# Routed experts on one Trainium2 core: the down projection's columns kept in natural order, with reads that step by 8 on TensorE

## The chip, the cores and the metric

The kernel runs on 1 core of one Trainium2 chip (trn2). The metric is the device time of one execution in microseconds. The kernel before takes 1144.38 us, the median of 3 runs (1144.2 to 1145.45).

## The reference, cut to what matters

One block of a streaming encoder: 16 meta tokens before 512 tokens of 1024 channels, a layer norm, a mixer (HGRN2 plus RG-LRU, merged and projected), a second norm, then a mixture of experts, and a last norm. The change touches only the mixture of experts:

```python
D_MODEL, SEQ, N_EXPERTS, TOP_K, D_EXPERT, D_SHARED = 1024, 512, 64, 6, 256, 256

def swiglu(x, w_gate, w_up, w_down):
    return (jax.nn.silu(x @ w_gate) * (x @ w_up)) @ w_down

def moe_ffn(h, router_w, router_bias, we_gate, we_up, we_down, ws_gate, ws_up, ws_down):
    scores = jax.nn.sigmoid(xt @ router_w)
    _, idx = lax.top_k(scores + router_bias, TOP_K)
    wts = s_sel / jnp.sum(s_sel, axis=-1, keepdims=True) * ROUTED_SCALE
    y = routed_experts(xt, idx, wts, we_gate, we_up, we_down) + swiglu(xt, ws_gate, ws_up, ws_down)

h = layer_norm(DEEPNORM_ALPHA * h + ffn, ln2_g, ln2_b)        # the end of the layer
```

Each token goes to 6 of 64 experts. An expert's result, weighted, is added to the rows of its tokens. All is in float32.

## The kernel before, in words

Three stages follow each other. The front (to about 500 us) projects the stream and runs the mixer, head by head. The routing stage (to about 588 us) projects the merged heads out, normalises, scores the experts, builds the tables of who goes where, and computes the shared experts. The expert stage then takes the experts in pairs and ends with the last layer norm. Every input array is laid out on the host before the launch (`layout`, L1723).

**Channels and blocks.** The 1024 channels are split over partitions as channel = 8 * p + k, with p the partition and k the block (KB = 8 blocks of P = 128). The accumulator of the expert stage, `accT[:, k]`, holds block k: on partition p, channel 8p + k, for all 512 tokens. When a row of tokens is turned onto the channels, a block is therefore read with a step of 8 floats (`xg[b][:, k::KB]`, L943).

**Down projections before.** The host permutes the columns of `ws_down` and `w_down` (`turned`, L1753 to L1756), so that the 128 columns of block k lie side by side. The down projection of a pair (`down`, L1542) streams these weights as the moving operand, 512 columns at a time, and gives `Y`: slots on the partitions (4 groups of 32), 1024 permuted columns. ScalarE copies it, weighted, into `y_hi` (rounded to fp32r), and VectorE writes the rest into `y_lo` (L1597, L1650). So a block of `y` is 128 neighbouring columns.

**The scatter** (`scatter`, L1505) adds a pair's results to the accumulator: for each of 8 blocks, both halves of the slots and both parts of y, a matmul with the block of y as the stationary operand (64 rows x 128 columns) and the selection matrix `ST` as the moving one (288 columns), 32 in all. VectorE adds the 8 sums to `accT` (L1635). It works on the pair before the one whose gate and up projections have just run.

**One turn of TensorE** is, in this order: gate and up (L1467, 32 matmuls, two chunks of weights), the next pair's rows turned (L943), its own activations turned (L1478), a look-up of a later pair's tokens (L906), the scatter of the pair before (L1513), down (L1548). There are 35 pairs. SyncE brings the weights, 6 chunks of 1 MB a pair, into a ring of three pairs; a chunk's place is free when the matmuls that read it three pairs earlier are done (`gu_done`, `y_done`).

**The finish** (`finish`, L1481) leaves the last pair's results out of `accT`. For each of four tiles of 128 tokens TensorE turns the 8 blocks of `accT` (L1494) into a pair of PSUM banks, in block order, and adds the last pair with `ST` as the stationary operand and `y_hi` and `y_lo` as the moving one, 512 columns each (L1501). ScalarE then sums and squares (L1612, L1614), VectorE normalises and puts the columns into natural order while it reads (L1694, L1698), and the tile is stored.

**The shared experts** (`shared_down`, L1124) use a block of `ws_dn` as the stationary operand (128 x 128) and the activations of all 512 tokens as the moving one, 2 matmuls a block.

A float32 matmul of the program appears in the trace as two instructions, each with its own load of the stationary operand; one on fp32r operands (y, ST) as one.

Of the kernel before, what the change touches and what calls it, by code (L numbers as in the profile page):

```python
# [18 lines left out]
P = 128  # L19
D = 1024  # L20
KB = D // P
# [18 lines left out]
E = 64  # L40
# [10 lines left out]
CHUNK_W = 2048  # L51
# [24 lines left out]
DOWN_BANK = (4, 5, 2, 3, 6, 7, 4, 5)  # L76
# [883 lines left out]
def out_and_route(nc, block, a, sem, sb, banks, pair, mem, top, raw_at, pairs):  # L960
# [20 lines left out]
    ws_dn = sb_first("ws_dn", [P, 2, D])  # L981
# [48 lines left out]
    aT = sb("shared_aT", [P, 2, T], at=pairs.y_lo_at)  # L1030
# [60 lines left out]
    def _(pe):  # L1091
# [32 lines left out]
        def shared_down(k):  # L1124
            if k == 4:

                pe.wait_ge(sem("tables_read"), 1)
            if k >= 6:
                pe.wait_ge(sem("shared_taken"), k - 5)

            for j in range(2):
                last = pe.matmul(banks[DOWN_BANK[k]][:, :], ws_dn[:, j, k * P:(k + 1) * P], aT[:, j], start=(j == 0), stop=(j == 1))  # L1132
            last.then_inc(sem("shared_done"), 1)

        project(2)
# [15 lines left out]
        for n, of in numbers:  # L1151
            for t, rows in of:
                last = pe.matmul(TOT[:, n * E:(n + 1) * E], ones_b[rows], chosen[rows, t, 0], start=(t == 0),
                                 stop=(t == of[-1][0]))
        for t in range(TT):
            for u in range(t):
                pe.matmul(PO[:, t * E:(t + 1) * E], ones_b[:], chosen[:, u, 0], start=(u == 0), stop=False)
            last = pe.matmul(PO[:, t * E:(t + 1) * E], before_b[:], chosen[:, t, 0], start=(t == 0), stop=True)
        last.then_inc(sem("place_done"), 1)
        for n, of in numbers:  # L1160
            for t, rows in of:
                last = pe.matmul(SM[:, n:n + 1], chosen[rows, t].rearrange("p a e -> p (a e)"), ones_b[rows, 0:1],
                                 start=(t == 0), stop=(t == of[-1][0]))
# [5 lines left out]
        for t in range(TT):  # L1169
            last = pe.transpose(PO[:, t * P:(t + 1) * P], pw[:, t], ident[:])  # L1170
# [4 lines left out]
        for t in range(TT):  # L1175
            o = of_tile(0, t)
# [214 lines left out]
def experts(nc, block, a, sem, mem, pairs, out):  # L1391
    ident, accT = mem["ident"], mem["accT"]
    GU, XT, Y, SUM, AT = pairs.GU, pairs.XT, pairs.Y, pairs.SUM, pairs.AT
# [10 lines left out]
    act_s, act_a, aT, y_hi, y_lo, ST = pairs.act_s, pairs.act_a, pairs.aT, pairs.y_hi, pairs.y_lo, pairs.ST  # L1404
# [46 lines left out]
    @block.tensor  # L1451
    def _(pe):
        def weights(b, c, turn):

            pe.wait_ge(sem(raw_here(b, c)), 16 * PAIR * turn + 16 * PAIR)
            return [chunk_at(mem, b, s, c) for s in both]

        def gate_up(p, b, turn, first=False):
            if not first:

                pe.wait_ge(sem("sum_free"), ADDS * p)
            for c in range(2):
                pe.wait_ge(sem("xgT_ready"), 2 * p + c + 1)
                w = weights(b, c, turn)
                for k in range(KB // 2):
                    for s in both:
                        last = pe.matmul(GU[half[s], :], xgT[:, (KB // 2) * c + k, half[s]],  # L1467
                                         w[s][:, k * 2 * F:(k + 1) * 2 * F],
                                         start=(c == 0 and k == 0), stop=(c == 1 and k == KB // 2 - 1))
                last.then_inc(sem("gu_done"), 1)  # L1470

        def turn_a(p):

            pe.wait_ge(sem("act_ready"), p + 1)
            for j in range(2):

                to = AT[:, j * P:(j + 1) * P].rearrange("p (h u s) -> p u h s", u=PAIR, h=2)
                last = pe.transpose(to, act_a[:, j * P:(j + 1) * P], ident[:])  # L1478
            last.then_inc(sem("at_done"), 1)

        def finish(p, b):  # L1481

            pe.wait_ge(sem("sum_free"), ADDS * p)

            pe.wait_ge(sem("look_free"), p + 3)
            pe.wait_ge(sem("aT_ready"), p)
            pe.wait_ge(sem("xgT_ready"), 2 * p + 2)
            for t in TILES:
                o = [LAST_AT[t][:, m * 512:(m + 1) * 512] for m in range(2)]
                rows = slice(t * P, (t + 1) * P)  # L1490
                for k in range(KB):
                    if t == TT - 1 and k == 0:
                        pe.wait_ge(sem("y_ready"), 2 * p)
                    pe.matmul(o[k // 4][:, k % 4 * P:(k % 4 + 1) * P], accT[:, k, rows], ident[:], start=(k % 4 == 0),  # L1494
                              stop=False, skip_group_check=True)
                if t == 0:
                    pe.wait_ge(sem("ST_ready"), p)
                    pe.wait_ge(sem("y_ready"), 2 * p)
                for m in range(2):
                    for part in (y_hi, y_lo):  # L1500
                        last = pe.matmul(o[m], ST[b][:, rows], part[:, m * 512:(m + 1) * 512], start=False,  # L1501
                                         stop=(part is y_lo), skip_group_check=True)
                last.then_inc(sem("tile_done"), 1)

        def scatter(p, b):  # L1505

            pe.wait_ge(sem("ST_ready"), p)
            pe.wait_ge(sem("y_ready"), 2 * p)
            def add_in(g, turn):
                for part in (y_hi, y_lo):  # L1510
                    for i in range(2):
                        of, cols = SIDES[(turn + i) % 2]
                        last = pe.matmul(SUM[g + i][:, cols], part[of, (g + i) * P:(g + i + 1) * P], ST[b][of, cols],  # L1513
                                         start=(turn == 0 and part is y_hi), stop=(turn == 1 and part is y_lo),
                                         skip_group_check=True)
                return last

            def first_half(g):
                if g == SHARED:

                    pe.wait_ge(sem("look_free"), p + THIRDS + 1)
                    pe.wait_ge(sem("xgT_ready"), 2 * p + 4)
                if g == LAST:

                    pe.wait_ge(sem("aT_ready"), p + 1)
                add_in(g, 0).then_inc(sem("half_done"), 1)

            def second_half(g):

                pe.wait_ge(sem("half_done"), HALVES * p - HALVES + g // 2 + 1)  # L1530
                add_in(g, 1).then_inc(sem("sum_done"), 2)

            first_half(0)
            first_half(2)
            second_half(0)
            first_half(4)
            second_half(2)
            first_half(6)
            second_half(4)
            second_half(6)  # L1540

        def down(p, b, turn):  # L1542
            w = weights(b, 2, turn)
            for m in range(2):
                for j in range(2):
                    for n in range(2 * PAIR):
                        rows = slice(n * HALF, (n + 1) * HALF)
                        last = pe.matmul(Y[m][rows, :], aT[:, j, rows],  # L1548
                                         w[n % PAIR][:, j * D + m * 512:j * D + (m + 1) * 512],
                                         start=(j == 0), stop=(j == 1), tile_position=(0, n * HALF))  # L1550
                last.then_inc(sem("y_done"), 1)

        pe.wait_ge(sem("look_free"), THIRDS)
        gate_up(0, 0, 0, True)
        pairs.turn_x(pe, 1, 16)
        turn_a(0)

        pe.wait_ge(sem("aT_ready"), 1)

        pe.wait_ge(sem("shared_taken"), KB)
        pairs.look_up(pe, 3, 0)
        down(0, 0, 0)

        def one(p, b, turn, next_here):
            gate_up(p, b, turn)

            pe.wait_ge(sem("sum_free"), ADDS * p)
            pairs.turn_x(pe, (b + 1) % THIRDS, next_here)
            turn_a(p)  # L1570
            pairs.look_up(pe, p + 3, b)
            scatter(p, (b + 2) % THIRDS)

            pe.wait_ge(sem("sum_free"), ADDS * p + 2)

            down(p, b, turn)

        one(1, 1, 0, 16)
        n_rounds = pairs.rounds(pe)
        with pe.Fori(0, n_rounds) as q:  # L1580
            for h in range(THIRDS):
                b = (h + 2) % THIRDS
                one(THIRDS * q + h + 2, b, q + (h > 0), 16 * q + 32)
        finish(THIRDS * n_rounds + 2, 1)

    @block.scalar
# [136 lines left out]
def layout(i):  # L1723

    w = {}
# [24 lines left out]
    w["router_w"] = i["router_w"][0].reshape(P, KB, E)  # L1750
    w["router_bias"] = i["router_bias"]
    w["ws_gate_up"] = np.concatenate([i["ws_gate"][0], i["ws_up"][0]], axis=1).reshape(P, KB, 2 * F)
    turned = np.arange(D).reshape(P, KB).T.reshape(D)  # L1753
    w["ws_down"] = i["ws_down"][0][:, turned].reshape(2, P, D).transpose(1, 0, 2)
    w["w_gate_up"] = np.concatenate([i["we_gate"][0], i["we_up"][0]], axis=2).reshape(E, P, 2, CHUNK_W)
    w["w_down"] = i["we_down"][0][:, :, turned].reshape(E, 2, P, D).transpose(0, 2, 1, 3).reshape(E, P, CHUNK_W)  # L1756
    n = np.arange(P)
    w["before"] = (n[:, None] < n[None]).astype(np.float32)
    w["before2"] = w["before"] * (n[:, None] // E == n[None] // E).astype(np.float32)
# [24 lines left out]
```

## Time and profile before

| | |
|---|---|
| median of 3 runs | 1144.38 us (1144.2 to 1145.45) |
| profiled execution, its own time | 1144.38 us |
| its span | 1142.5 us |
| mean granted TensorE clock | 0.994 |
| PE busy | 1091.0 us (95%), 7764 matmuls |
| PEld (loads of stationary operands) | 705.8 us (62%), 7764 |
| DVE, ACT, POOL busy | 723.6, 445.4, 209.8 us |
| DMA | 286.73 MB, mean 251 GB/s |

Times are of one execution, from the hardware profiler. PE is TensorE's matmuls, PEld its loads of stationary operands, which overlap the matmuls; DVE is VectorE, ACT ScalarE, POOL GpSimd, SP SyncE. L12 is line 12 of the kernel. A matmul's start is recorded and its end is modelled, so matmuls overlap in the trace, and their spacing says more than their length. In the page's slices the span is cut into 40 equal parts of 28.6 us. After a "<-" stand what is read: for a matmul first the moving operand, then the stationary one.

### The profile page before, as it was taken

How to read it: one execution, taken by the hardware profiler on the slowest of the kernel's cores; microseconds unless marked ns; L12 is line 12 of the kernel's file. 1: busy time of each engine (PE TensorE's matmuls, PEld its weight loads, DVE VectorE, ACT ScalarE, POOL GpSimd, SP SyncE). 2: the span in 40 equal slices, each digit the busy share in tenths (PEclk: the TensorE clock that was granted, in tenths of full speed). 3: DMA queues.
4: the chain of work that ended last, by engine and by line, in shares of the span. 5: the costliest groups of instructions: out<-in, count | busy, mean ns of one | idle time of the engine just before them, and what ended most of it. 6: DMA issues, size and time to landing. Idle time of an engine off the chain costs nothing.

```text
span 1142.5 us, 20707 instructions
## 1 busy us (share of the span) xinstructions
PE 1091.0 (95%) x7764; PEld 705.8 (62%) x7764; DVE 723.6 (63%) x1302; ACT 445.4 (39%) x696; POOL 209.8 (18%) x119
## 2 busy tenths in 40 slices
PE   5999999999999999999999999999999999999996
PEld 4889888888888888656444444444444443444444
DVE  8858585858585868685735555555555445554556
ACT  6766665766666656502012222211222111221215
POOL 1433333424243424400010000000000000000000
PEclk9999999999999999999999999999999999999998
DMA  6121212122121303149389999999999999999972
GB/s 242 42 111 42 112 46 108 56 99 78 75 96 59 118 35 134 52 177 374 142 317 419 420 418 421 421 419 421 421 421 419 420 415 418 414 416 417 415 328 80
DMA packets 48324, 286.73 MB, mean 251 GB/s; under 512 B 8994, under 2 KB 10530, under 8 KB 16528
## 3 DMA queue, kind: packets, MB, share of 16 engines
q1 hardware_dynamic: 43088, 272.98, 58.7%
q0 software_dynamic: 5184, 12.98, 2.9%
q8 instruction: 43, 0.70, 0.2%
q14 instruction: 9, 0.07, 0.0%
HBM read 287.64 MB, written 4.19 MB: 255 GB/s over the span
## 4 chain that ended last, share of the span: by engine, by line
SPq 24%; PE 24%; DMA 3%; issue 2%; DVE 2%; ACT 1%; DVEq 0%
SPq L827 22%; PE pair L1467 8%; PE pair L1548 4%; PE pair L1513 3%; DMA first<-in_w_gate_up 3%; SPq L1438 2%; PE pair L1119 2%; PE pair L1132 1%; PE pair L943 1%; PE pair L194 1%; PE pair L196 1%; DVE raw L1694 0%; ACT first L1614 0%; DVE table L1346 0%; PE pair L1112 0%
## 5 line engine op out<-in xcount | busy, mean ns | idle before, releaser
L403 PE MATMUL pair<-hT,w_parts 128*128 128x264 f32 (+1 forms) x2112 | 379.5, 339 | 1.4 <-DVE hT L674 1.0
L403 PEld LDWEIGHTS pair<-hT,w_parts 128*128 128x128 f32 x2112 | 321.0, 189 | 47.1 <-issue 3.7
L250 POOL TENSOR_TENSOR w_parts<-w_raw,w_parts 128x1024 fp32r<-128x1024 f32 x66 | 162.5, 2464 | 296.5 <-ACT w_parts L244 285.0
L1467 PE MATMUL pair<-raw,xgT 128*64 128x512 f32 x768 | 172.3, 596 | 13.1 <-DMA raw<-in_w_gate_up 10.1
L1635 DVE TENSOR_TENSOR accT<-accT,pair 128x512 f32<-128x512 f32 x272 | 165.5, 680 | 16.2 <-PE pair L1513 16.2
L1467 PEld LDWEIGHTS pair<-raw,xgT 128*64 128x64 f32 x768 | 58.3, 137 | 127.5 <-issue 127.5
L1628 DVE TENSOR_TENSOR act_a<-act_s,pair 128x256 f32<-128x256 f32 x35 | 14.7, 421 | 192.7 <-ACT act_s L1590 192.7
L935 POOL DMA_INDIRECT xg<-h_rows,idx x36 | 35.9, 997 | 525.6 <-DVE idx L929 472.3
L1597 ACT ACTIVATE y_hi<-pair,small 128x512 fp32r<-128x512 f32 x70 | 48.1, 688 | 168.8 <-PE pair L1548 168.8
L1590 ACT ACTIVATE act_s<-pair 128x256 f32<-128x256 f32 x35 | 13.5, 385 | 249.3 <-PE pair L1467 249.3
L1548 PE MATMUL pair<-raw,aT 128*32 128x512 f32 x768 | 87.4, 595 | 0.0
L1467 PE MATMUL pair<-first,xgT 128*64 128x512 f32 x352 | 79.1, 596 | 6.5 <-DMA first<-in_w_gate_up 5.2
L1513 PE MATMUL pair<-ST,y_hi 64*128 64x288 f32 x544 | 81.1, 321 | 0.0
L1513 PE MATMUL pair<-ST,y_lo 64*128 64x288 f32 x544 | 75.0, 291 | 0.0
L244 ACT ACTIVATE w_parts<-w_raw 128x1024 fp32r<-128x1024 f32 x67 | 70.3, 1050 | 0.0
L1467 PEld LDWEIGHTS pair<-first,xgT 128*64 128x64 f32 x352 | 25.5, 137 | 60.4 <-issue 60.4
L1650 DVE SCALAR_TENSOR_TENSOR y_lo<-pair,small,y_hi 128x512 fp32r<-128x512 f32 x70 | 52.3, 747 | 10.9 <-ACT y_hi L1597 10.9
L1513 PEld LDWEIGHTS pair<-ST,y_hi 64*128 64x128 f32 x544 | 51.1, 184 | 2.9
L943 PEld LDWEIGHTS pair<-ident,xg 128*128 128x128 f32 x288 | 35.0, 194 | 28.9 <-issue 28.4
L1548 PEld LDWEIGHTS pair<-raw,aT 128*32 128x32 f32 x768 | 22.5, 109 | 48.3 <-issue 45.4
L741 DVE SCALAR_TENSOR_TENSOR xc<-xr,par,xc 128x528 f32<-128x528 f32 x24 | 51.8, 2159 | 0.6
L1513 PEld LDWEIGHTS pair<-ST,y_lo 64*128 64x128 f32 x544 | 51.5, 185 | 0.0
(304 smaller groups left out, 1336.1 us busy)
## 6 DMA issues: line engine op xcount, KB each, us to landing
raw<-in_w_gate_up SPq DMA_DIRECT2D x96, 1024.0 KB
raw<-in_w_down SPq DMA_DIRECT2D x48, 1024.0 KB
first<-in_w_gate_up SPq DMA_DIRECT2D x44, 1024.0 KB
w_raw<-in_w_in SPq DMA_DIRECT2D x36, 1024.0 KB, 6.6
first<-in_w_down SPq DMA_DIRECT2D x22, 1024.0 KB
xin<-in_x SPq DMA_DIRECT2D x4, 512.0 KB, 5.3
ws_gu<-in_ws_gate_up SPq DMA_DIRECT2D x1, 2048.0 KB, 7.7
h_rows<-acc SPq DMA_DIRECT2D x4, 512.0 KB, 20.3
```

Of the source, the lines that this page charges most:

```text
L244: act.activation(w[:, n % PARTS, 0], w_raw[:, n // 2, n % 2], ACT.Copy).then_inc(sem("w_hi_ready"), 1)
L250: pool.tensor_tensor(w[:, n % PARTS, 1], w_raw[:, n // 2, n % 2], w[:, n % PARTS, 0].bitcast(F32), ALU.subtract).then_inc(sem("w_lo_ready" ...
L403: last = pe.matmul(o, w[:, n % PARTS, pw, k * P:(k + 1) * P], hT[ph][:, k, of], start=(k == 0 and m == 0), stop=(k == KB - 1 and m == 2))
L741: ins = v.scalar_tensor_tensor(xc[:], xr[:, i:i + TA], c(C_W0 + i), xc[:], ALU.mult, ALU.add)
L827: return sp.dma_start(to, src).then_inc(sem(name), 16)
L943: last = pe.transpose(self.by_item(self.XT[k // 4][:, (k % 4) * P:(k % 4 + 1) * P]), self.xg[b][:, k::KB], self.mem["ident"][:])
L1467: last = pe.matmul(GU[half[s], :], xgT[:, (KB // 2) * c + k, half[s]], w[s][:, k * 2 * F:(k + 1) * 2 * F], start=(c == 0 and k == 0), stop ...
L1513: last = pe.matmul(SUM[g + i][:, cols], part[of, (g + i) * P:(g + i + 1) * P], ST[b][of, cols], start=(turn == 0 and part is y_hi), stop=( ...
L1548: last = pe.matmul(Y[m][rows, :], aT[:, j, rows], w[n % PAIR][:, j * D + m * 512:j * D + (m + 1) * 512], start=(j == 0), stop=(j == 1), ti ...
L1597: act.activation(y_hi[:, m * 512:(m + 1) * 512], Y[m], ACT.Copy, scale=w_now)\
L1635: v.tensor_tensor(accT[:, g], accT[:, g], SUM[g], ALU.add).then_inc(sem("sum_free"), 1)
L1650: v.scalar_tensor_tensor(y_lo[:, cols], Y[m], w_now, y_hi[:, cols].bitcast(F32), ALU.mult, ALU.subtract).then_inc(sem("y_ready"), 1)
```

## The change

The host keeps the columns of both down weights in natural order. A block is then every eighth column, so the three readers on TensorE step by 8 floats: the shared down projection and the scatter in their stationary operand, the finish in its moving one. The results that they form are the same as before, element for element. No instruction is added, taken out or put elsewhere; shapes and sizes stay.

```diff
@@ shared_down
             for j in range(2):
-                last = pe.matmul(banks[DOWN_BANK[k]][:, :], ws_dn[:, j, k * P:(k + 1) * P], aT[:, j], start=(j == 0), stop=(j == 1))
+                last = pe.matmul(banks[DOWN_BANK[k]][:, :], ws_dn[:, j, k::KB], aT[:, j], start=(j == 0), stop=(j == 1))
@@ finish
                 for m in range(2):
                     for part in (y_hi, y_lo):
-                        last = pe.matmul(o[m], ST[b][:, rows], part[:, m * 512:(m + 1) * 512], start=False,
-                                         stop=(part is y_lo), skip_group_check=True)
+                        last = pe.matmul(o[m].rearrange("p (k c) -> p k c", k=KB // 2), ST[b][:, rows],
+                                         part[:].rearrange("p (c k) -> p k c", k=KB)[:, m * KB // 2:(m + 1) * KB // 2],
+                                         start=False, stop=(part is y_lo), skip_group_check=True)
@@ scatter
                     for i in range(2):
                         of, cols = SIDES[(turn + i) % 2]
-                        last = pe.matmul(SUM[g + i][:, cols], part[of, (g + i) * P:(g + i + 1) * P], ST[b][of, cols],
+                        last = pe.matmul(SUM[g + i][:, cols], part[of, g + i::KB], ST[b][of, cols],
                                          start=(turn == 0 and part is y_hi), stop=(turn == 1 and part is y_lo),
                                          skip_group_check=True)
@@ layout
-    turned = np.arange(D).reshape(P, KB).T.reshape(D)
-    w["ws_down"] = i["ws_down"][0][:, turned].reshape(2, P, D).transpose(1, 0, 2)
+    w["ws_down"] = i["ws_down"][0].reshape(2, P, D).transpose(1, 0, 2)
-    w["w_down"] = i["we_down"][0][:, :, turned].reshape(E, 2, P, D).transpose(0, 2, 1, 3).reshape(E, P, CHUNK_W)
+    w["w_down"] = i["we_down"][0].reshape(E, 2, P, D).transpose(0, 2, 1, 3).reshape(E, P, CHUNK_W)
```

## Rows read from the trace of the kernel before

**Rows 1.** The page, busy time and slices: tenths busy, granted clock, GB/s.

```profile
PE 1091.0 (95%) x7764; PEld 705.8 (62%) x7764; DVE 723.6 (63%) x1302; ACT 445.4 (39%) x696; POOL 209.8 (18%) x119
...
PEclk9999999999999999999999999999999999999998
...
GB/s 242 42 111 42 112 46 108 56 99 78 75 96 59 118 35 134 52 177 374 142 317 419 420 418 421 421 419 421 421 421 419 420 415 418 414 416 417 415 328 80
```

**Rows 2.** Waits of PE, 600 to 1142 us: total us, times, longest.

```profile
PE pair L1467 <- DMA raw<-in_w_gate_up: 10.1, 9, 1.3
PE pair L1467 <- DMA first<-in_w_gate_up: 5.2, 5, 1.2
```

**Rows 3.** Timeline of PE: start us, us, engine, line, operation [idle before].

```profile
608.89 0.44 PE L1478 MATMUL pair<-ident,act_a 128*128 128x128 f32 x2
...
623.62 0.44 PE L1478 MATMUL pair<-ident,act_a 128*128 128x128 f32 x2
...
1069.15 0.44 PE L1478 MATMUL pair<-ident,act_a 128*128 128x128 f32 x2
...
1079.94 3.65 PE L1467 MATMUL pair<-first,xgT 128*64 128x512 f32 x16 [0.41 <-DMA first<-in_w_gate_up]
...
1084.52 0.44 PE L1478 MATMUL pair<-ident,act_a 128*128 128x128 f32 x2
...
1099.51 0.44 PE L1478 MATMUL pair<-ident,act_a 128*128 128x128 f32 x2
...
1114.26 0.44 PE L1478 MATMUL pair<-ident,act_a 128*128 128x128 f32 x2
```

**Rows 4.** Groups by shape, whole span: busy us, mean ns of one.

```profile
L1513 PEld LDWEIGHTS pair<-ST,y_hi 64*128 64x128 f32 x544 | 51.1, 184 | 2.9
L943 PEld LDWEIGHTS pair<-ident,xg 128*128 128x128 f32 x288 | 35.0, 194 | 28.9 <-issue 28.4 <-DVE accT L1365 0.4
L1548 PEld LDWEIGHTS pair<-raw,aT 128*32 128x32 f32 x768 | 22.5, 109 | 48.3 <-issue 45.4 <-DVE accT L1635 3.0
L1494 PEld LDWEIGHTS pair<-ident,accT 128*128 128x128 f32 x64 | 7.7, 191 | 1.4 <-issue 1.1
L1478 PEld LDWEIGHTS pair<-ident,act_a 128*128 128x128 f32 x70 | 7.0, 141 | 1.2
```

**Rows 5.** Timeline of one scatter, 908 to 912 us.

```profile
908.69 0.40 PE L1513 MATMUL pair<-ST,y_hi 64*128 64x288 f32 x2
...
909.06 0.30 PE L1513 MATMUL pair<-ST,y_hi 64*128 64x288 f32 x2
909.06 0.19 PEld L1513 LDWEIGHTS pair<-ST,y_lo 64*128 64x128 f32 x2
...
909.19 0.29 PE L1513 MATMUL pair<-ST,y_lo 64*128 64x288 f32 x2
...
911.20 3.64 PE L1548 MATMUL pair<-raw,aT 128*32 128x512 f32 x32
```

**Rows 6.** Timeline of the finish, 1120 to 1140 us.

```profile
1123.42 0.40 PE L1501 MATMUL pair<-y_hi,ST 128*128 128x512 f32 x1
1123.66 0.40 PE L1501 MATMUL pair<-y_lo,ST 128*128 128x512 f32 x1
1123.89 1.95 PE L1494 MATMUL pair<-ident,accT 128*128 128x128 f32 x16
...
1126.61 1.95 PE L1494 MATMUL pair<-ident,accT 128*128 128x128 f32 x16
...
1130.21 1.00 ACT L1612 ACTIVATE first<-pair 128x1024 f32<-128x1024 f32 x1
...
1131.80 0.40 PE L1501 MATMUL pair<-y_lo,ST 128*128 128x512 f32 x1
...
1133.48 1.00 ACT L1612 ACTIVATE first<-pair 128x1024 f32<-128x1024 f32 x1
```

**Rows 7.** Timeline of the shared down projection.

```profile
579.98 3.68 PE L1132 MATMUL pair<-shared_aT,ws_dn 128*128 128x512 f32 x8
```

## The prediction, made before the changed kernel was run

> **What bounds the kernel now.** I read the page's slices first, then the waits of TensorE in the expert stage, then its timeline at both ends of that stage, then the groups of weight loads.
>
> The page says PE 95% busy, which invites the answer "TensorE". The slices [rows 1] show something else: from the twenty-second slice to the thirty-eighth the DMA engines move 414 to 421 GB/s without a break. The stage of routed experts (588 to 1121 us) thus runs against the memory for most of its length. The waits [rows 2] say how much that leaves TensorE: 15.3 us (10.1 + 5.2) in 14 waits for gate/up weights. The timeline gives the same by periods [rows 3]. One pair of experts, from one transposition of the activations (L1478) to the next, takes 14.73 us early (608.89 to 623.62), where TensorE never waits, and 15.4 to 16.2 us late (1069.15 to 1084.52 is 15.37). From 608.89 to 1114.26 there are 33 periods in 505.4 us; at 14.75 us each they would be 486.8 us. So TensorE has **18.6 us of slack** in the whole stage, or 18.6 / 34 = 0.55 us for each of the 34 scatters. After the last wait for data (1079.94) there is none: three scatters (after 1084.52, 1099.51 and 1114.26) and the finish stand bare on the path.
>
> In the scatter [rows 5] the matmuls come in couples, one on the lower 64 partitions and one on the upper, started together; the couples are 0.13 us apart (909.06, 909.19), each moving 288 columns. The loads of the next couple run beside the matmuls of this one. Sixteen couples make 2.5 us (908.69 to 911.20).
>
> In the finish [rows 6] each of four tiles costs TensorE 2.71 us: 16 matmuls that turn the accumulator (1.95 us), and 4 of 512 moving columns, 0.23 us apart. ScalarE's turn comes every 3.27 us (1130.21 to 1133.48), so TensorE runs ahead: its last tile is done at 1131.80 + 0.40 = 1132.20, and ScalarE comes for it at 1133.48. TensorE has 1.28 us in hand there, but nothing in hand at tile 0.
>
> **The change, part by part.** No instruction is added, removed or moved, and no transfer changes its size: w_down and ws_down lie in memory with their columns in natural order, and three reads on TensorE step by 8 floats (32 bytes) where they read neighbours.
>
> *The scatter, 34 x 32 stationary loads (L1513).* What does a stepped load cost? The transpositions of the gathered rows (L943) already read their stationary operand with exactly this step. Their load takes 194 ns, against 141 ns of a transposition that reads neighbours (L1478) [rows 4]: **+53 ns for 128 columns, 0.41 ns a column**. That would be dear, but the ordinary loads are slower to begin with. From 32 to 128 columns they take 109 and 191 ns (L1548, L1494): 82 ns over 96 columns, 0.85 ns a column, 109 ns for 128. A stepped transposing load at 194 ns takes as long as an ordinary unstepped one at 191. I read this as two limits, not a sum: a stepped read delivers a column every 0.85 ns or so, and an ordinary load takes no more than that anyway. Then the 1088 loads stay at 185 ns. Lower bound of the price: 0, since nothing in the edit shortens a read. Upper bound: the step doubles an ordinary load as well, 109 to 218 ns; then couples start every 0.22 us instead of 0.13, 16 x 0.085 = 1.36 us a scatter. I take 0, because the row with the same step stands at the ordinary load's own duration. What hides it: the couples are spaced by their matmuls at 0.13 us, so a load may grow from 109 to 130 ns unseen; and what shows beyond that, up to 0.55 us a scatter, vanishes in the waits for weights except in the last three scatters.
>
> The Trainium skill speaks against this part: "Advanced Engine Details and Errata", section "Memory Cachelines", says SBUF has lines of 16 bytes, that a read needs at least two hits on a line to absorb the access latency, and that a different line on each access is penalised. Each of the new reads is on a line of its own. L943's 53 ns agree with it for transposing loads; whether an ordinary load pays on top of its own pace no row here shows. Taken as a doubling it gives the second case below.
>
> *The shared experts' down projection, 16 x 2 loads (L1132).* Their matmuls come 0.43 us apart (8 in 3.68 us [rows 7]), so even a load of twice the length fits beside the matmul before. It would show at most at the starts of the four bursts, 4 x 0.11 = 0.4 us, and then taken from the 18.6 us of slack. Cost: 0.
>
> *The finish, 16 matmuls with a stepped moving operand (L1501).* Here the operand moves at one column per 0.23 us / 512 = 0.45 ns, the fast pace, so the step should be felt. No row shows a moving operand with such a step. The nearest is again the +0.41 ns a column of L943: 512 x 0.41 = 0.21 us a matmul, 0.85 us a tile, 3.4 us over four tiles. Of it 1.28 us is covered by ScalarE, which lags behind: the last tile is done at 1132.20 + 3.4 = 1135.6, ScalarE starts it then instead of at 1133.48, and the rest of the chain follows unchanged (3.27 us a tile on ScalarE is less than TensorE's new 3.56, so ScalarE now waits at each tile). **+2.1 us.** Bounds: 0 if the moving read hides the step, and, if each stepped column costs two of the 0.85 ns, 1.70 less 0.45, 0.64 us a matmul, 10.2 us less 1.3 is +8.9. I take 2.1: it is the price that this step has in this trace for the only read that runs at the fast pace.
>
> *Sum.* 0 + 0 + 2.1. The profiled execution took 1144.38 us with a span of 1142.5, and 1144.38 is also the median of the three runs (1144.2 to 1145.45), so no correction. 1144.4 + 2.1 = **1146.5 us**, 0.18% more. A measurement of this kernel can tell about 0.2% (2.3 us) from no change, so the forecast lies just inside "same".
>
> **The rivals.**
>
> *The loads double (the other side).* Each scatter costs 1.36 us more, that is 0.81 more than the 0.55 that the memory leaves. The pair's period becomes 14.75 + 1.36 = 16.11 us, and TensorE, not the memory, sets the end: 34 x 1.36 = 46.2, less 18.6 of slack, +27.6, with the finish +29.7: **1174 us**. It decides from 0.55 us a scatter, 34 ns a couple, a load of 109 + 21 + 34 = 164 ns for its 128 columns. 
>
> *The loads are slowed part of the way, from 109 to between 164 and 200 ns.* At 180 ns a couple is 0.05 us longer, 0.8 us a scatter, 34 x 0.8 - 18.6 = +8.6, with the finish 1155; at 164 ns only the last three scatters show (3 x 0.55 = 1.7), 1148. For it: two 64-row loads and two matmuls read at once there, which L943 never does.
>
> *The moving read hides the step too.* Then nothing changes: **1144.4 us**. For it: there is no row of a stepped moving operand. Against it: it runs twice as fast as the loads.
>
> *The moving read pays more than the load did*, between 0.3 and 0.64 us a matmul: +3.5 to +8.9, **1148 to 1153 us**.
>
> That the edit does nothing at all, by the operands being laid out contiguous on the way, can be excluded: y keeps its place, written by ScalarE and VectorE in whole rows.
>
> **How the numbers follow.** Loads hidden and the moving read at +0.21 us: 0.55. Everything hidden: 0.12. Moving read dearer: 0.10. Loads part of the way: 0.08. Loads doubled: 0.15. The time is that of the first. The range runs from 1143.9 (everything hidden, and the spread of the runs) to 1153 (the upper bound of the finish, and the milder half of the partial case); it leaves out the doubled loads and little else. Slower by over 0.2%: 0.15 + 0.08 + 0.10, and about a fifth of the first case, whose 2.1 us lies close under the 2.3 us, 0.12: 0.45. Faster: 0.03, for no part can gain and only scatter of the runs would give it. Within 0.2%: 0.52.
>
> **What would show it.** In the profile after: the group of scatter loads (L1513, one line further down) near 185 ns and couples still 0.13 us apart; early periods between activations' transpositions still 14.75 us; waits of TensorE for gate/up weights still near 15 us; the matmuls of the finish about 0.44 us apart instead of 0.23, and ScalarE waiting for TensorE at every tile instead of once. The forecast is wrong on its main step if the early period grows by more than 0.5 us and the 15 us of waits are gone, and wrong on the finish if the four matmuls stay 0.23 us apart.

## The result, and the profile after

The changed kernel takes **1176.49 us** (median of 4 runs, 1175.53 to 1178.86) against 1144.91 us for the kernel before in the same comparison (1144.2 to 1146.52): a ratio of **1.0276, 95% interval 1.0257 to 1.0297**. The forecast was 1146.5 us with a range to 1153; the time lies outside it. It lies 2.5 us from the rival in which the loads double (1174 us). The profiled execution has a span of 1175.0 us, 32.5 more than before.

The page after, busy time, two slice rows, and the first row of the chain that ended last:

```profile
PE 1143.8 (97%) x7764; PEld 763.8 (65%) x7764; DVE 727.3 (62%) x1302; ACT 445.7 (38%) x696; POOL 209.7 (18%) x119
...
PEclk9999999999999999999999999999999999999999
...
GB/s 235 42 108 47 104 69 80 111 40 148 1 149 2 149 4 177 0 313 361 156 358 420 419 417 420 416 411 416 417 412 420 413 411 411 410 421 417 376 9 72
...
PE 49%; DMA 1%; ACT 0%; DVE 0%; issue 0%; POOLq 0%; DVEq 0%
```

The number of matmuls and loads is the same as in [rows 1], the granted clock is full, and the memory still moves 410 to 421 GB/s from the twenty-second slice to the thirty-seventh. But the chain now runs through TensorE for half of the span, where the kernel before had a quarter in TensorE and a quarter in SyncE's issuing of transfers (SPq):

```profile
SPq 24%; PE 24%; DMA 3%; issue 2%; DVE 2%; ACT 1%; DVEq 0%
```

And the waits for gate/up weights of [rows 2] are gone: TensorE waits for no weights between 600 and 1174 us. The loads, in the groups by shape (busy us, mean ns of one; compare [rows 4]):

```profile
L1514 PEld LDWEIGHTS pair<-ST,y_lo 64*128 64x128 f32 x544 | 94.3, 335 | 0.0
L1514 PEld LDWEIGHTS pair<-ST,y_hi 64*128 64x128 f32 x544 | 93.3, 332 | 0.8
L943 PEld LDWEIGHTS pair<-ident,xg 128*128 128x128 f32 x288 | 34.9, 194 | 30.0 <-issue 28.4 <-DVE accT L1365 1.7
L1132 PEld LDWEIGHTS pair<-shared_aT,ws_dn 128*128 128x128 f32 x32 | 9.7, 316 | 3.3 <-DVE shared_aT L1326 0.5
L1494 PEld LDWEIGHTS pair<-ident,accT 128*128 128x128 f32 x64 | 7.8, 193 | 2.2 <-issue 2.2
```

A load of the scatter takes 332 to 335 ns where it took 184 to 185. The loads that were not edited (L943, L1494) are as before. The timeline, first of a scatter (compare [rows 5]), then of the periods (compare [rows 3]):

```profile
918.57 0.53 PE L1514 MATMUL pair<-ST,y_hi 64*128 64x288 f32 x2
918.78 0.34 PEld L1514 LDWEIGHTS pair<-ST,y_lo 64*128 64x128 f32 x2
...
919.02 0.34 PEld L1514 LDWEIGHTS pair<-ST,y_hi 64*128 64x128 f32 x2
919.17 0.41 PE L1514 MATMUL pair<-ST,y_hi 64*128 64x288 f32 x2
919.27 0.34 PEld L1514 LDWEIGHTS pair<-ST,y_lo 64*128 64x128 f32 x2
919.42 0.41 PE L1514 MATMUL pair<-ST,y_lo 64*128 64x288 f32 x2
...
922.66 0.64 PE L1549 MATMUL pair<-first,aT 128*32 128x512 f32 x4
```

```profile
611.58 0.44 PE L1478 MATMUL pair<-ident,act_a 128*128 128x128 f32 x2
...
627.72 0.44 PE L1478 MATMUL pair<-ident,act_a 128*128 128x128 f32 x2
...
1144.00 0.44 PE L1478 MATMUL pair<-ident,act_a 128*128 128x128 f32 x2
```

Couples of matmuls are 0.24 us apart instead of 0.13, a scatter takes 4.09 us (918.57 to 922.66) instead of 2.51, and a period is 16.14 us from the first pair on. The work of a couple is the same. Its loads start 0.24 us apart as well (918.78, 919.02, 919.27), each couple of loads before the one ahead of it has ended (0.34 us), and each couple of matmuls starts 0.15 us after its own loads. So the pace is that of the loads.

The scatter grew by 1.58 us, the period only by 1.39. The difference stands between down and the next gate and up, here in the first of these periods, before and after:

```profile
610.51 4.87 DVE L1635 TENSOR_TENSOR accT<-accT,pair 128x512 f32<-128x512 f32 x8 [0.34 <-PE pair L1513]
611.85 3.64 PE L1548 MATMUL pair<-raw,aT 128*32 128x512 f32 x32
615.61 7.09 PE L1467 MATMUL pair<-first,xgT 128*64 128x512 f32 x32
```

```profile
613.83 4.87 DVE L1636 TENSOR_TENSOR accT<-accT,pair 128x512 f32<-128x512 f32 x8 [0.97 <-PE pair L1514]
616.12 3.64 PE L1549 MATMUL pair<-raw,aT 128*32 128x512 f32 x32
619.70 7.09 PE L1467 MATMUL pair<-first,xgT 128*64 128x512 f32 x32
```

Gate and up may start only when VectorE has added all eight sums (L1461). Before, they started 3.76 us after down did, 0.23 us after VectorE was done (610.51 + 4.87 = 615.38). Now VectorE is done a microsecond before them (618.70), and they start 3.58 us after down. So about 0.19 us of every early period was a wait for VectorE that the prediction took for TensorE's own work, and a scatter can grow by that much at no cost.

From 611.58 to 1144.00 there are 33 periods in 532.4 us, against 505.4 before: **+27.0 us** of the 32.5 are here.

The finish. First a row of the kernel before that the rows do not have, its first tile; then the changed kernel, first and last tile (compare [rows 6]):

```profile
1121.08 2.05 PE L1494 MATMUL pair<-ident,accT 128*128 128x128 f32 x16 [0.22 <-issue]
```

```profile
1152.12 2.05 PE L1494 MATMUL pair<-ident,accT 128*128 128x128 f32 x16
...
1154.84 0.62 PE L1501 MATMUL pair<-y_hi,ST 128*128 128x512 f32 x1
1155.27 0.62 PE L1501 MATMUL pair<-y_lo,ST 128*128 128x512 f32 x1
...
1165.79 0.62 PE L1501 MATMUL pair<-y_lo,ST 128*128 128x512 f32 x1
...
1166.44 1.02 ACT L1613 ACTIVATE first<-pair 128x1024 f32<-128x1024 f32 x1 [0.56 <-PE pair L1501]
```

The matmuls are 0.43 us apart instead of 0.23, and ScalarE waits for TensorE at the last tile, too. From the first tile's start to ScalarE's start on the last, the finish takes 14.3 us (1152.12 to 1166.44) against 12.4 (1121.08 to 1133.48): **+1.9 us**. From the last L1478 to the finish it is 8.12 us (1144.00 to 1152.12) against 6.82 (1114.26 to 1121.08), the last scatter, less what comes back behind down: +1.3. The rest of the 32.5 us is the start of the stage (611.58 against 608.89, +2.7) and the very end (-0.5). The start is not put down to the change: in the runs below (the stepped down projection aside) the same point lies between 606.5 and 611.9 us, and the earliest is that of the run with the stepped shared down projection.

### The profile page after: what moved, and what is told of

It reads as the page before. It is cut to its first block, busy times and chain, and to the rows that moved or that the text cites. A ratio compares the mean times of both kernels' runs of the same rounds, so it can differ in the third digit from the quotient of the medians.

```text
span 1175.0 us, 20707 instructions
## 1 busy us (share of the span) xinstructions
PE 1143.8 (97%) x7764; PEld 763.8 (65%) x7764; DVE 727.3 (62%) x1302; ACT 445.7 (38%) x696; POOL 209.7 (18%) x119
## 4 chain that ended last, share of the span: by engine, by line
PE 49%; DMA 1%; ACT 0%; DVE 0%; issue 0%; POOLq 0%; DVEq 0%
PE pair L1467 21%; PE pair L1514 12%; PE pair L1549 11%; PE pair L943 3%; PE pair L1478 1%; DMA xg<-h_rows,idx 1%; PE pair L1494 1%; PE pair L1501 1%; PE pair L1132 0%; PE pair L906 0%; DVE raw L1699 0%; DVE raw L1695 0%; ACT first L1615 0%; ACT first L1613 0%; ACT xgT L956 0%
## 5 line engine op out<-in xcount | busy, mean ns | idle before, releaser
L1467 PEld LDWEIGHTS pair<-raw,xgT 128*64 128x64 f32 x768 | 53.0, 137 | 115.8 <-issue 115.8
L1514 PE MATMUL pair<-ST,y_hi 64*128 64x288 f32 x544 | 117.0, 417 | 0.0
L1514 PE MATMUL pair<-ST,y_lo 64*128 64x288 f32 x544 | 112.4, 400 | 0.0
L1514 PEld LDWEIGHTS pair<-ST,y_lo 64*128 64x128 f32 x544 | 94.3, 335 | 0.0
L1514 PEld LDWEIGHTS pair<-ST,y_hi 64*128 64x128 f32 x544 | 93.3, 332 | 0.8
L943 PEld LDWEIGHTS pair<-ident,xg 128*128 128x128 f32 x288 | 34.9, 194 | 30.0 <-issue 28.4
## 6 DMA issues: line engine op xcount, KB each, us to landing
raw<-in_w_down SPq DMA_DIRECT2D x48, 1024.0 KB, 11.9
first<-in_w_gate_up SPq DMA_DIRECT2D x44, 1024.0 KB, 15.3
```

The source lines that it names most:

```text
L943: last = pe.transpose(self.by_item(self.XT[k // 4][:, (k % 4) * P:(k % 4 + 1) * P]), self.xg[b][:, k::KB], self.mem["ident"][:])
L1514: last = pe.matmul(SUM[g + i][:, cols], part[of, g + i::KB], ST[b][of, cols], start=(turn == 0 and part is y_hi), stop=(turn == 1 and part ...
```

## The experiments

All were run beside the kernel before, whose median in the three calls was 1145.1, 1145.7 and 1145.5 us. Theory A was formed from the profile after: a stepped load takes 150 ns more (184 to 334), the couples of the scatter are then spaced by loads, and the surplus counts as far as it exceeds the slack against the memory. Where a step leaves the results in the wrong columns, the expectation says so.

### Scatter alone

```diff
-  SUM[g + i][:, cols], part[of, (g + i) * P:(g + i + 1) * P], ST[b][of, cols]
+  SUM[g + i][:, cols], part[of, g + i::KB], ST[b][of, cols]
```

> The kernel before with the step of 8 in the scatter's stationary operand alone; the weights keep their permuted columns, so what is added to the accumulator is not the reference's. Theory A (each stepped load takes twice as long, the couples of matmuls go from 0.13 to 0.24 us apart, TensorE sets the pace): period 16.13 us from the first pair on, no waits for gate/up weights, 34 x 1.38 less 18.6 of slack = +28.3 us, 1173 us. Theory B (most of the loss sits elsewhere, in the finish or the shared experts, or comes from the order of columns in memory): clearly less, under +20 us.

Measured: 1174.26 us (4 runs), ratio 1.0259 (1.0234 to 1.0284), +29.1 us. Early periods are 16.15 us, with no wait for weights:

```profile
610.07 0.44 PE L1478 MATMUL pair<-ident,act_a 128*128 128x128 f32 x2
...
626.22 0.44 PE L1478 MATMUL pair<-ident,act_a 128*128 128x128 f32 x2
```

So the scatter's stationary operand carries nearly all of the loss. The weights lie here as in the kernel before, so their order in memory has no part in these 29.1 us.

### Finish alone

```diff
-  o[m], ST[b][:, rows], part[:, m * 512:(m + 1) * 512]
+  o[m].rearrange("p (k c) -> p k c", k=4), ST[b][:, rows],
+  part[:].rearrange("p (c k) -> p k c", k=8)[:, m * 4:(m + 1) * 4]
```

> The kernel before with the step of 8 in the finish's moving operand alone; the last pair's share then goes to the wrong channels. Theory A: matmuls 0.43 us apart instead of 0.23, ScalarE waits at each tile, +1.9 us as in the changed kernel's own timeline, 1146.8 us, period and waits in the expert stage unchanged. Theory B: the finish carries several us, over +4.

Measured: 1146.46 us, ratio 1.0015 (1.0004 to 1.0026), +1.3 us on the medians; the interval holds the expected 1.9. Matmuls 0.43 us apart, waits for weights unchanged (9.9 and 5.4 us). The size that the prediction gave this part (+2.1) holds by itself.

### Half of the scatter's loads

```diff
-  part[of, (g + i) * P:(g + i + 1) * P]
+  (part[of, g + i::KB] if part is y_lo else part[of, (g + i) * P:(g + i + 1) * P])
```

> The kernel before with the step in half of the scatter's loads, those of y_lo (y_hi stays contiguous; the sums are not the reference's). Tests the account of the slack. Theory A (a load's surplus lengthens the period, and 18.6 us of it vanish in the waits for weights): period 14.75 + 0.69 = 15.44 us in the early part and 16.2 in the late part, 34 x 0.69 - 18.6 = +4.9 us, 1149.8 us. Theory B (the loss is proportional to the stepped loads): half of 28, +14 us, 1159 us.

Measured: 1146.28 us, ratio 1.0008 (0.9997 to 1.0018). Its timeline, and its waits for weights (us in total, times, longest):

```profile
915.80 0.30 PE L1513 MATMUL pair<-ST,y_hi 64*128 64x288 f32 x2
915.94 0.40 PE L1513 MATMUL pair<-ST,y_lo 64*128 64x288 f32 x2
916.18 0.29 PE L1513 MATMUL pair<-ST,y_hi 64*128 64x288 f32 x2
```

```profile
PE pair L1467 <- DMA raw<-in_w_gate_up: 1.4, 2, 0.7
PE pair L1467 <- DMA first<-in_w_gate_up: 0.7, 1, 0.7
```

Each y_lo couple comes 0.24 us before the next, each y_hi couple 0.14. The scatter takes 3.19 us (from 914.95 to 918.14), 0.68 more and as expected, but the period grew only to 15.24 us, by 0.49: the 0.19 us for which gate and up had waited for VectorE are used up first (they start 3.57 us after down). Below the 0.55 us of slack nearly everything else vanishes: 34 x 0.49 = 16.7 us of longer periods show as +1.1, and the waits for weights shrank from 15.3 to 2.1 us. Theory B (+14) is excluded. My number for A (+4.9) missed because it left out the wait for VectorE.

### The copies put y into block order

```diff
 # the changed kernel (shared projection with its step), but scatter and finish
 # read neighbours as before, and
+  natural = lambda y, m: y.rearrange("p (k c) -> p k c", k=KB)[:, :, m * 64:(m + 1) * 64]
-  act.activation(y_hi[:, m * 512:(m + 1) * 512], Y[m], ACT.Copy, scale=w_now)
+  act.activation(natural(y_hi[:], m), Y[m].rearrange("p (c k) -> p k c", k=KB), ACT.Copy, scale=w_now)
 # y_lo on VectorE likewise
```

> The changed kernel (weights with natural columns, the shared projection with its step), but ScalarE and VectorE put y into block order as they copy it out of PSUM, reading PSUM with a step of 8 and writing runs of 64 columns; the scatter and the finish read neighbours again. Theory A (the step costs only on TensorE): copies stay at 688 and 750 ns, as before the change, and the time is that of the kernel before within 0.3%, 1145 us. Theory B (a stepped read of PSUM slows the copies): they double, +0.7 us for each of four copies in a pair's chain; the chain from the last down matmul to y ready grows from 2.3 us to about 4.5, which still ends before the next scatter, so the time stays within 1% but the copies' rows show it.

Measured: 1146.19 us, ratio 1.0009 (0.9998 to 1.0019): not told apart from the kernel before (+1.1 us, the interval reaches 2.2), with the weights in natural order. The groups of the two copies and of the scatter's loads:

```profile
L1650 DVE SCALAR_TENSOR_TENSOR y_lo<-pair,small,y_hi 128x512 fp32r<-128x512 f32 x70 | 52.4, 748 | 10.8 <-ACT y_hi L1598 8.9 <-issue 1.9
L1598 ACT ACTIVATE y_hi<-pair,small 128x512 fp32r<-128x512 f32 x70 | 48.1, 688 | 168.8 <-PE pair L1549 168.8
L1514 PEld LDWEIGHTS pair<-ST,y_lo 64*128 64x128 f32 x544 | 51.5, 185 | 0.0
```

ScalarE's copy takes 688 ns and VectorE's 748, as in the changed kernel (688 and 750), though they now read PSUM with a step of 8. This does what the change does without its loss. It is not faster than the kernel before.

### Steps of 2, 4 and 3

```diff
 # step 2; 4 and 3 likewise (finish at step 3: two runs of 256)
+  scatter: part[of, ((g + i) % 4) * P * 2 + (g + i) // 4:((g + i) % 4 + 1) * P * 2:2]
+  shared:  ws_dn[:, j, (k % 4) * P * 2 + k // 4:(k % 4 + 1) * P * 2:2]
+  finish:  part[:].rearrange("p (c k) -> p k c", k=2)[:, m * 1:(m + 1) * 1]
```

> The kernel before with all three stepped reads at a step of 2 floats (8 bytes) instead of 8; the columns are then not the reference's. Theory L (lines of 16 bytes: two neighbours of a step of 2 still share a line): loads stay at 185 ns, finish matmuls 0.23 us apart, 1145 us. Theory S (any step but 1 halves the read): loads 334 ns, couples 0.24 us apart, finish 0.43, 1176 us, as at a step of 8.

> The same at a step of 4 floats (16 bytes). Theory L: every read is on its own line of 16 bytes, so it costs what the step of 8 costs, loads 334 ns, 1176 us. Theory S: the same. Theory M (the price grows with the step): loads between 185 and 334 ns, and a time between.

> All three stepped reads at a step of 3 floats (12 bytes); the columns are not the reference's. At 2 the scatter's loads took 192 ns, at 4 326 ns. Theory L (what counts is how many lines of 16 bytes a load touches): 128 columns at 12 bytes touch 96 lines against 64 and 128, so the load falls between, near 260 ns, couples near 0.17 to 0.2 us, 1150 to 1160 us. Theory T (a threshold between 8 and 12 bytes): 326 ns, 1171 us. Theory U (a threshold between 12 and 16 bytes): 192 ns, 1147 us.

Measured: step 2 1146.88 us (ratio 1.0012, 1.0000 to 1.0023), step 3 1148.31 us (1.0018, 1.0002 to 1.0034), step 4 1170.65 us (2 runs, 1.0218, 1.0196 to 1.0239). The scatter's loads at steps 2, 3 and 4, in this order:

```profile
L1514 PEld LDWEIGHTS pair<-ST,y_lo 64*128 64x128 f32 x544 | 53.5, 193 | 0.0
```

```profile
L1514 PEld LDWEIGHTS pair<-ST,y_lo 64*128 64x128 f32 x544 | 72.2, 261 | 0.0
```

```profile
L1514 PEld LDWEIGHTS pair<-ST,y_lo 64*128 64x128 f32 x544 | 89.9, 327 | 0.0
```

With the step of 1 (185, the kernel before) and of 8 (335, the changed kernel):

| step, floats | 1 | 2 | 3 | 4 | 8 |
|---|---|---|---|---|---|
| load of 128 columns, ns | 185 | 193 | 261 | 327 | 335 |
| 16-byte lines that it touches | 32 | 64 | 96 | 128 | 128 |
| finish matmul to matmul, us | 0.23 | 0.45 | 0.45 | 0.46 | 0.43 |

The load follows the number of lines from 64 on: 68 ns more for 32 more lines, then 66 for the next 32, then 8 for twice the step at the same number of lines. "Advanced Engine Details and Errata" of the Trainium skill, section "Memory Cachelines", has lines of 16 bytes, of which two hits absorb the latency while a new line each time is penalised. The loads of this case agree with it: nearly nothing at a step of 2 (193 against 185 ns), the full price from 4 on, and the expectation of 260 ns at step 3 came from counting such lines. A price by the step in bytes, up to 16, would fit these five figures as well.

Theory L missed elsewhere. At step 3 the couples are 0.18 us apart, as it expected, and the period is 15.10 us, yet 34 x 0.35 = 11.9 us lie within the slack, and the time stayed under its 1150 to 1160 us. At step 4 a period is 16.00 us, and 34 x 1.25 - 18.6, with 1.9 for the finish, is 25.8 us against 25.0 measured. And the moving fp32r operand behaves otherwise than the loads: it takes twice as long at a step of 2 already (0.45 us instead of 0.23), where theory L expected 0.23. Two hits on a line would leave that step free by the Trainium skill's rule; the measurement decides.

### Shared down projection alone

```diff
-  ws_dn[:, j, k * P:(k + 1) * P]
+  ws_dn[:, j, k::KB]
```

> The kernel before with the step in the shared down projection alone (its output columns are then in the wrong order). Both theories: loads of L1132 from 190 to about 313 ns, hidden beside matmuls 0.43 us apart but for the first of each of four bursts, 0.4 us, which the slack before the waits for weights takes up: 1144.9 us, no difference. A rival: the burst starts delay the first pair and with it the issue of weights, +1 us or more.

Measured: 1145.4 us, ratio 0.9998 (0.9988 to 1.0008). Its loads take 316 ns instead of 190 (their mean in the run of the finish alone) and cost nothing that the time shows, as the prediction had it: between matmuls 0.43 us apart there is room for them.

### The down projection reads with the step

```diff
 # weights in natural order, shared projection with its step;
 # y comes out in block order; scatter and finish as before
-  Y[m][rows, :], aT[:, j, rows], w[n % PAIR][:, j * D + m * 512:j * D + (m + 1) * 512]
+  Y[m][rows, :].rearrange("p (k c) -> p k c", k=KB // 2), aT[:, j, rows],
+  w[n % PAIR][:, j * D:(j + 1) * D].rearrange("p (c k) -> p k c", k=KB)[:, m * KB // 2:(m + 1) * KB // 2]
```

> Weights with natural columns, but here the down projection itself reads them with a step of 8 as its moving float32 operand, so that y comes out in block order and scatter and finish read neighbours; the output is the reference's. It asks whether the price is a share or a floor. Theory R (a step halves the pace of every read of TensorE, whatever that pace is): down's matmul groups go from 0.43 to 0.85 us apart, down takes 7.1 us instead of 3.6, period 18.2 us, 34 x 3.4 - 18.6 = +98 us, 1243 us. Theory F (a stepped column takes no less than 0.83 ns, the pace at which a float32 moving operand is read anyway): down stays at 3.6 us, 1145 us.

Measured: 1257.11 us (2 runs), ratio 1.0972 (1.0948 to 1.0996), +111.4 us. One period, and its down projection:

```profile
652.26 0.44 PE L1478 MATMUL pair<-ident,act_a 128*128 128x128 f32 x2
...
655.22 7.54 PE L1548 MATMUL pair<-raw,aT 128*32 128x512 f32 x32
...
670.72 0.44 PE L1478 MATMUL pair<-ident,act_a 128*128 128x128 f32 x2
```

Down takes 7.5 us instead of 3.64, the period 18.46. There is no floor of 0.83 ns below which a step of 8 is hidden: theory F, which is the reasoning of my prediction carried to another operand, is refuted. Theory R, a step halves every pace, has the direction and not the size: the groups of down are 0.93 us apart, not 0.85, and the time is 14 us above its 1243. The account of the slack holds even this far out: 34 x 3.7 = 125.8, less 18.6, and 3.9 for the first pair (which has no scatter but a down projection) is 111.1.

### Pairs of neighbours in the finish

```diff
+  part[:].rearrange("p (a k e) -> p k a e", k=KB, e=2)[:, m * 4:(m + 1) * 4]
```

> The kernel before with the finish's moving operand read as pairs of neighbours, the pairs 8 x 2 floats apart (64 bytes); the last pair's share goes to wrong channels. Steps of 2, 4 and 8 all took about 0.45 us a matmul instead of 0.23. Theory N (two neighbours in one fetch are what the fast pace needs): 0.23 us, and the time of the kernel before. Theory L (every pair lies on a new line of 16 bytes): 0.3 to 0.45 us, up to +2 us.

Measured: 1146.35 us, ratio 1.0009 (0.9996 to 1.0022). The time cannot tell it from the kernel before, but its timeline can:

```profile
1122.64 0.62 PE L1501 MATMUL pair<-y_hi,ST 128*128 128x512 f32 x1
1123.07 0.62 PE L1501 MATMUL pair<-y_lo,ST 128*128 128x512 f32 x1
```

0.43 us: two neighbours to a line do not bring the fast pace of this operand back. Theory N is refuted.

### Down at a step of 2

```diff
-  w[n % PAIR][:, j * D + m * 512:j * D + (m + 1) * 512]
+  w[n % PAIR][:, j * D + m:(j + 1) * D:2]
```

> The kernel before with the down projection's float32 moving operand read at a step of 2 floats; the columns of y are then not in block order. At a step of 8 its matmul groups took 0.9 us instead of 0.43. Theory O (operands that are read at 0.83 ns a column, as the ordinary loads are, do not feel a step of 2): 0.43 us, down 3.6 us, 1145 us. Theory M (a moving operand feels any step, as the fp32r one does): 0.85 us or more, period 18 us, 1240 us or more.

Measured: 1144.77 us, ratio 0.9994 (0.9982 to 1.0007); the group of its matmuls with one down, and the group at a step of 8 for comparison (mean 595 ns where neighbours are read):

```profile
L1548 PE MATMUL pair<-raw,aT 128*32 128x512 f32 x768 | 91.5, 615 | 0.0
```

```profile
614.12 3.81 PE L1548 MATMUL pair<-raw,aT 128*32 128x512 f32 x32
```

```profile
L1548 PE MATMUL pair<-raw,aT 128*32 128x512 f32 x768 | 180.8, 1096 | 0.0
```

A float32 moving operand is like an ordinary load: a step of 8 bytes costs 20 ns in 595, one of 32 bytes nearly doubles it. Theory O holds but for that remainder: down takes 3.81 us instead of 3.64, and this 0.17 us stays within the 0.19 us for which gate and up wait for VectorE anyway (the period is 14.76 us).

## Why the prediction was wrong, point by point

- **What bounds the kernel: right, with one wait overlooked.** The slack of 0.55 us a period, and none in the last three, carried every experiment: +0.49 a period shows as +1.1 us, +1.39 (the scatter alone) as +29.1, +3.7 as +111.4. But in the early periods TensorE was not without waits: 0.19 us of each went to VectorE's adds, so a longer scatter had more cover than the prediction counted.
- **The scatter's loads: wrong, and the whole miss.** The step that failed is "I read this as two limits, not a sum": L943's stepped transposing load (194 ns) equals an ordinary unstepped one (191) [rows 4], so I took 0.85 ns a column as a floor for stepped reads that ordinary loads already stand on. Two different things happened to have the same length. So the term of the scatter stood at 0, and the runs put +29.1 us there: its loads take 332 to 336 ns instead of 185, and both signs that the prediction named for its main step being wrong are there (the early period grew by 1.4 us, the 15 us of waits are gone). The step costs an ordinary load more than it costs L943's on any reading: +150 ns against +53, and if some 82 ns of each load are a fixed part (an estimate: 109 ns for 32 columns less 27), 2.5 times (103 to 253) against 1.9 (59 to 112).
- **The rival with a doubled load: the right mechanism, the number in part by luck.** It stood in the text with its mechanism, its condition and its price, at 0.15. It gave 16.11 us a period (16.14) and 1174 us (1176.5). The doubling was too little (0.24 us a couple, not 0.22, so 16 x 0.11 = 1.76 by its formula, not 1.36), and two things that the formula left out took nearly as much away: 0.18 us of pauses at the turns between blocks, since 16 couples at 0.13 make 2.1 us and not the 2.5 that a scatter took before, and the 0.19 us of the wait for VectorE. The evidence against the rival was one coincidence of two rows, and a rule of the Trainium skill spoke for it, with which the measured loads agree; that is no ground for 0.15 and a range that stops short of it.
- **Cover of the loads: right in kind, the point too low.** It said 164 ns is the point from which the time moves. At 176 ns net (step 3: 258, the mean of both parts, less 82) the period grew by only 0.35 us, still under the 0.55, and the time by 2.8, which is the finish (1.9) and three bare periods (1.05); at 245 (step 4) by 1.25 and 25. The point lies between the two.
- **Shared down projection: right**, 0 by 1145.4 against 1145.7 us.
- **Finish: right in path and size, the size by luck.** Forecast 0.44 us a matmul and +2.1 us; measured 0.43, +1.9 in the profile and +1.3 (0.5 to 3.0 by the interval) in the time. ScalarE waits at every tile, as forecast. But the +0.41 ns a column came from a load, and this operand does not behave like one: it pays the same at a step of 2, where a load pays 8 ns.
- **That the natural order in memory costs nothing: right** as far as the runs can tell. The scatter and the finish alone, without that order, add up to 30.4 of the 31.6 us, and the reordering copies, with it, leave at most 2.2.

The sum with the measured growth of a period is 34 x 1.38 - 18.6 = 28.3, and 1.9 for the finish: 30.2, 1175.1 us against 1176.5 measured.

What stays open: why the moving fp32r operand takes 0.43 to 0.46 us at every pattern tried but plain neighbours, even at pairs of neighbours; why L943's load pays so much less for the same step; and why stepped couples are 0.24 us apart where the first two loads of a scatter start 0.21 us apart (918.57, 918.78). The reads of the moving operand beside a load may lengthen it: with the stepped down projection its loads, which no edit touches, take 124 ns instead of 109.

```profile
L1548 PEld LDWEIGHTS pair<-raw,aT 128*32 128x32 f32 x768 | 25.2, 124 | 115.7 <-issue 110.4 <-DVE accT L1635 5.2
```

No run tried this in the scatter.

## What to carry to other kernels

When a row shows what a property costs in one mode (+53 ns on a fast load), work out both what it means as an increment and what it means as a factor in the mode you need; if the verdict hangs on which it is, the range has to hold both. With 4-byte elements as here, keep stationary operands, and float32 moving ones, at a step of at most 8 bytes, and an fp32r moving operand at neighbours; if an order has to be changed, try the copy out of PSUM, whose cost did not show here. And before pricing work on an engine that looks 95% busy, sum its waits, those for the other engines too: here 0.55 us more a period was free, 0.19 us of a longer scatter before that, and what came on top was paid in full.

## What the runs showed of the hardware that was not expected

- A load of 128 columns: 185, 193, 261, 327 and 335 ns at steps of 1, 2, 3, 4 and 8 floats for the fp32r operand of the scatter (64 rows), and 190, 196, 253, 311 and 316 ns for the plain float32 one of the shared projection (128 rows).
- The load of a transposition reads the same 128 x 128 floats at a step of 8 in 194 ns (L943) against 316 of an ordinary one, and neighbours in 141 (L1478) against 190.
- A moving operand of 512 columns: float32 615 ns at a step of 2 against 595 with neighbours, 1096 ns at 8; fp32r from 0.23 us to 0.45 at a step of 2 already.
- ScalarE and VectorE read PSUM at a step of 8 floats, and write runs of 64 columns, in the time of a plain copy (688 and 748 ns).
